# Lag products in four column quarters, and some weight low parts on VectorE, in the first stage of a one-core encoder kernel

## What was changed

Four column quarters, and low parts on VectorE.

Before, the eight lag products of a step all went to the same 32 columns of the array (PSUM partitions 0 to 31), side by side in a PSUM bank, with the two terms of each sum next to each other in the order. After, each direction and pair has 32 columns of its own (partitions 0, 32, 64, 96), and the order takes the first term of all four, then the second. The copy, the completion and the store of the rows follow this layout: two copies of 64 partitions, one multiply-add in place of two, and one addition. VectorE's completion no longer waits for the store of the step before; the copy still does.

The low parts of tiles 8 to 29 move from GpSimd to VectorE, at fixed places between the parts of its S5 steps, and the loads of tiles 9 to 29 are issued at fixed groups, later than before. At group 21 the queue then no longer holds a weight load ahead of the first load of `ut`. Two small loads of `d_skip` and two small additions come in ahead of the S5 tables.

```diff
                 def lag_store(b):
                     sp.wait_ge(row_copy, 2 * (b + 1))
                     sp.wait_ge(row_done, b + 1)
-                    sp.dma_start(d["lagrow"][4 * b:4 * b + 4].rearrange("(j g) c n -> (g c) j n", j=2),
-                                 rows[:, :, :, :].rearrange("p j l c -> p j (l c)")).then_inc(lag_out, 16)
+                    sp.dma_start(d["lagrow"][4 * b:4 * b + 4].rearrange("q c n -> (q c) n"),
+                                 rows[:, :, :].rearrange("p l c -> p (l c)")).then_inc(lag_out, 16)
...
-                for a in range(2):
+                for a in range(4):
                     sp.dma_start(dsk[a * GC:(a + 1) * GC, 0:G5 - a], d["d_skip"][:, a:G5]).then_inc(s5_in, 16)
...
                 for n in range(NG):
-                    while nxt < NW and nxt - 2 <= order[n][0] and n >= 6:
+                    while nxt <= LATE and nxt - 2 <= order[n][0] and n >= 6:
                         w_load(nxt)
                         nxt += 1
...
                         lag_load((n - LEAD) // PER)
+                    if nxt > LATE and n == 3 * nxt - 5 and nxt < NW:
+                        w_load(nxt)
+                        nxt += 1
...
                 for n in range(6, NG):
-                    while nxt < NW and nxt - 1 <= order[n][0]:
+                    while nxt < LATE and nxt - 1 <= order[n][0]:
                         w_lo(nxt)
                         nxt += 1
...
-                    for to, at in ((slice(0, 7), slice(TC, 2 * TC - GC)), (slice(8, 15), slice(GC, TC))):
-                        act.activation(rows[:, :, to, :].rearrange("p j l c -> p j (l c)"),
-                                       pk[0:2 * GC, :].rearrange("p (j n) -> p j n", j=2)[:, :, at], ACT.Copy).then_inc(row_copy, 1)
+                    for to, dr, at in ((slice(0, 8), 1, slice(0, TC)), (slice(8, 15), 0, slice(GC, TC))):
+                        act.activation(rows[:, to, :].rearrange("p l c -> p (l c)"), pk[64 * dr:64 * dr + 64, at], ACT.Copy).then_inc(row_copy, 1)
...
                 def lag_rows(b):
                     dve.wait_ge(row_copy, 2 * (b + 1))
-                    k4 = pk[0:2 * GC, :].rearrange("p (j n) -> p j n", j=2)
                     if b:
-                        dve.wait_ge(lag_out, 16 * b)
                         dve.wait_ge(row_done, b)
-                    for j in range(2):
-                        dve.scalar_tensor_tensor(mid[:, j, :], ident2[:, :], dsk[:, 4 * b + 2 * j:4 * b + 2 * j + 1], k4[:, j, 0:GC],
-                                                 ALU.mult, ALU.add).then_inc(mid_done, 1)
-                    dve.wait_ge(mid_done, 2 * (b + 1))
-                    tt(rows[:, :, 7, :], mid[:, :, :], k4[:, :, 2 * TC - GC:2 * TC], ALU.add).then_inc(row_done, 1)
+                    dve.scalar_tensor_tensor(mid[:, :], ident4[:, :], dsk[:, 4 * b:4 * b + 1], pk[0:64, 0:GC],
+                                             ALU.mult, ALU.add).then_inc(mid_done, 1)
+                    dve.wait_ge(mid_done, b + 1)
+                    tt(rows[:, 7, :], mid[:, :], rows[:, 7, :], ALU.add).then_inc(row_done, 1)
...
+                def w_lo(k):
+                    dve.wait_ge(whi_done, k + 1)
+                    a, b, c = wlo[k % 2][:, :, :], wraw[:, :, :], whi[k % 2][:, :, :]
+                    if tiles[k][0] == "za":
+                        a, b, c = grouped(a), by_group(b), grouped(c)
+                    tt(a, b, c.bitcast(F32), ALU.subtract).then_inc(wlo_done, 1)
+
+                def weights(n):
+
+                    k = (n + 2) // 3
+                    if n % 3 == 1 and LATE <= k < NW:
+                        w_lo(k)
...
                 for b in range(NB):
+                    first = LEAD + PER * b
                     if b + 1 < NB:
                         inputs(b + 1)
+                    weights(first)
                     rotate(b, 0)
                     if b + 1 < NB:
                         outputs(b + 1)
+                    weights(first + 1)
                     rotate(b, 1)
+                    weights(first + 2)
                     scan(b)
                     unrotate(b)
+                    weights(first + 3)
                     if b + 1 < NB:
                         lag_rows(b + 1)
                         turns(b + 1)
+                weights(LEAD + PER * NB)
...
-                    for j in range(2):
+                    for x in range(2):
                         for dr in range(2):
-                            for x in range(2):
-                                mm = pe.matmul(pk[0:2 * GC, (2 * j + dr) * TC:(2 * j + dr + 1) * TC], bbd[b % 2][:, x, dr, j, :],
+                            for j in range(2):
+                                at = 64 * dr + 32 * j
+                                mm = pe.matmul(pk[at:at + 2 * GC, 0:TC], bbd[b % 2][:, x, dr, j, :],
                                                cp[b % 2][:, x, dr, j, dr * GC:dr * GC + TC], start=(x == 0), stop=(x == 1),
                                                skip_group_check=True)
```

More of the change, by code:

```diff
@@ L200, in even_front @@
     PER = 4
+    LATE = 8
     w = d["e_w_in"].rearrange("(k p) n -> p k n", p=P)
@@ L231, in even_front @@
         gcol = s.sb("gcol", [P, KT])
-        dsk = s.sb("dsk", [2 * GC, G5])
-        ident2 = s.sb("ident2", [2 * GC, GC])
+        dsk = s.sb("dsk", [4 * GC, G5])
+        ident4 = s.sb("ident4", [4 * GC, GC])
         ss = [s.sb(f"ss{u}", [P, 4]) for u in range(4)]
@@ L244, in even_front @@
         wt = s.sb("wt", [P, 4, TC])
-        rows = s.sb("rows", [2 * GC, 2, 15, GC])
-        mid = s.sb("mid", [2 * GC, 2, GC])
+        rows = s.sb("rows", [4 * GC, 15, GC])
+        mid = s.sb("mid", [4 * GC, GC])
         area = s.sb("area", [P, 36 * NC + 1024 + 2304 + 1024])
@@ L556, in _ @@
                 done = catch_up(4, done)
-                act.wait_ge(s5_in, 80)
+                act.wait_ge(s5_in, 112)
                 act.activation(small[:, 3, :], small[:, 2, :], ACT.Exp).then_inc(sin_out, 1)
@@ L646, in sm @@
                     return keep[:, :] if k == 15 else small[:, k, :]
-                dve.wait_ge(s5_in, 80)
+                dve.wait_ge(s5_in, 112)
                 dve.wait_ge(sin_out, 1)
-                link(tt(ident2[:, :], ident[0:2 * GC, 0:GC], ident[0:2 * GC, GC:2 * GC], ALU.add))
+                link(tt(ident4[:, :], ident[0:4 * GC, 0:GC], ident[0:4 * GC, GC:2 * GC], ALU.add))
+                for k in (2, 3):
+                    link(tt(ident4[:, :], ident4[:, :], ident[0:4 * GC, k * GC:(k + 1) * GC], ALU.add))
                 link(dve.tensor_scalar(sm(0), sm(0), -1e-4, None, ALU.min))
```

## The computation

```python
u_a, z_a, c_q, c_kv, k_rope, z_b = _split(h @ w_in, EVEN_SPLITS)
g = jax.nn.gelu(_s5(u_a, lam_re, lam_im, log_dt, b_re, b_im, c_re, c_im, d_skip))
...
# _s5: 64 groups of 16 channels, 64 states each
y = uf * d_skip.astype(F32)
for d in range(2):
    ...
    bu = jnp.einsum('blgc,gpc->blgp', ug, b_bar)
    xs = _diag_scan(lam_bar, bu, reverse=(d == 1))
    y = y + jnp.real(jnp.einsum('blgp,gcp->blgc', xs, c)).reshape(bsz, L, W)
```

## Where the time went without the edit

| | us |
|---|---|
| median of 3 runs | 3352.53 (3351.24 to 3352.66) |
| the profiled execution, its own time | 3351.49 |
| its span in the profile | 3349.9 |
| TensorE (PE) matmuls busy | 3254.7 (97%) |
| TensorE weight loads (PEld) busy | 2708.5 (81%) |
| VectorE (DVE) busy | 1666.9 (50%) |
| ScalarE (ACT) busy | 1426.9 (43%) |
| GpSimd (POOL) busy | 661.5 (20%) |
| mean DMA rate | 110 GB/s |

### Its profile

One profiled execution on the slowest core, in us unless ns is written; L12 is line 12 of the kernel. 1 busy time (PEld: TensorE's weight loads), 2 busy tenths in 40 slices (PEclk: granted clock), 3 DMA queues, 4 the chain that ended last, 5 costly groups with the idle time before them and its releaser, 6 DMA issues. The chain is left out here.

```text
span 3349.9 us, 44180 instructions
## 1 busy us (share of the span) xinstructions
PE 3254.7 (97%) x16472; PEld 2708.5 (81%) x16472; DVE 1666.9 (50%) x3113; ACT 1426.9 (43%) x2567; POOL 661.5 (20%) x458
## 2 busy tenths in 40 slices
PE   7999999999799999999999999999999999999999
PEld 6788888877588888788878888888888888887887
DVE  4899999836655565531223223232222523666311
ACT  5233232233466666520134535556445325664200
POOL 4212122122201111023221111011110212331231
PEclk9999999999899999999999999999999999999999
DMA  5333333367521111353333232232323344445521
GB/s 134 89 83 101 86 94 91 87 189 242 178 60 39 48 53 40 91 173 106 108 120 108 78 125 72 92 116 78 115 70 95 117 174 163 133 135 176 173 91 61
DMA packets 431620, 367.07 MB, mean 110 GB/s; under 512 B 76984, under 2 KB 367288, under 8 KB 431408
## 3 DMA queue, kind: packets, MB, share of 16 engines
q1 hardware_dynamic: 346400, 270.64, 28.0%
q10 hardware_dynamic: 85008, 93.61, 8.0%
HBM read 237.29 MB, written 126.86 MB: 109 GB/s over the span
## 5 line engine op out<-in xcount | busy, mean ns | idle before, releaser
L2787 ACT ACTIVATE eow_w1raw<-of_ring 128x512 f32<-128x512 f32 x218 | 126.7, 596 | 397.5 <-PE of_ring L3188 394.7
L879 PE MATMUL ef_ring<-ef_hhi,ef_whi 128*128 128x512 f32 x720 | 288.8, 401 | 1.9 <-issue 1.0
L881 PE MATMUL ef_ring<-ef_hhi,ef_wlo 128*128 128x512 f32 x720 | 281.3, 391 | 0.0
L880 PE MATMUL ef_ring<-ef_hlo,ef_whi 128*128 128x512 f32 x720 | 281.1, 390 | 0.0
L405 POOL TENSOR_TENSOR ef_wlo<-ef_wraw,ef_whi 128x1024 fp32r<-128x1024 f32 x29 | 86.1, 2970 | 482.4 <-ACT ef_whi L454 482.4
L3014 DVE SCALAR_TENSOR_TENSOR of_state<-of_state,of_small,of_tv 128x256 f32<-128x256 f32 x64 | 56.1, 877 | 242.0 <-ACT of_tv L2849 239.8
L879 PEld LDWEIGHTS ef_ring<-ef_hhi,ef_whi 128*128 128x128 f32 x720 | 135.5, 188 | 41.5 <-issue 14.7
L516 ACT ACTIVATE ef_stage<-ef_ring 128x512 f32<-128x512 f32 x90 | 53.5, 594 | 266.7 <-PE ef_ring L881 266.5
L881 PEld LDWEIGHTS ef_ring<-ef_hhi,ef_wlo 128*128 128x128 f32 x720 | 135.5, 188 | 29.3
L880 PEld LDWEIGHTS ef_ring<-ef_hlo,ef_whi 128*128 128x128 f32 x720 | 135.8, 189 | 26.1
L2704 POOL TENSOR_TENSOR eo_w0lo<-of_wraw,eo_w0hi 128x1024 fp32r<-128x1024 f32 x27 | 66.7, 2469 | 453.1 <-ACT eo_w0hi L2741 453.1
(11 more groups left out here) (663 smaller groups left out, 9403.0 us busy)
## 6 DMA issues: line engine op xcount, KB each, us to landing
of_wraw<-o_w_in SPq DMA_DIRECT2D x53, 512.0 KB, 3.9
ef_wraw<-e_w_in SPq DMA_DIRECT2D x29, 512.0 KB, 4.1
s_tmo<-eow_w1raw ACTq DMA_DIRECT2D x48, 256.0 KB, 2.3
ow_raw<-s_yt SPq DMA_DIRECT2D x18, 512.0 KB, 5.3
ow_raw<-o_w_out SPq DMA_DIRECT2D x16, 512.0 KB, 5.3
s_uc<-ef_stage ACTq DMA_DIRECT2D x24, 256.0 KB, 2.6
ef_ut<-s_uc SPq DMA_DIRECT2D x16, 384.0 KB, 4.1
s_za<-ef_stage ACTq DMA_DIRECT2D x24, 256.0 KB, 2.4
```

The source lines that it names most:

```text
L879: pe.matmul(out, ah, hhi[:, f, tc], start=(f == 0), stop=False)
L880: pe.matmul(out, ah, hlo[:, f, tc], start=False, stop=False)
L881: mm = pe.matmul(out, al, hhi[:, f, tc], start=False, stop=(f == KT - 1))
L2787: act.activation(stage[i % 4][:, :], ring[i % 3][:, :] if i else start.first, func, scale=GK ** -0.5 if name == "q" else 1.0).then_inc(eva ...
```

## On the chip

The kernel now needs 0.77% less time.

The kernel after takes 3324.64 us (median of 4 runs, 3324.08 to 3328.5), the kernel before 3351.89 us (median of 4): a ratio of 0.9923, with a 95% interval of 0.991 to 0.9935. That is 27 us less by the medians, and 22 to 30 us by the interval. The forecast was 3337 us, with a range of 3329 to 3348: the direction was right, the gain was larger than the range allowed.

The account below looks back on a forecast made before the run. The prediction took TensorE to bound the S5 steps, busy 508.88 of 510 us, with VectorE close behind. Lag products (13 us) and the lost 2.82 us wait summed to about -16 us: 3337 us, range 3329 to 3348.

Parts of the forecast that it names:

- the lag term: TensorE's 16 lag matmuls per S5 step: 1.0 to 1.2 us instead of 1.93, about 13 us over 16 steps.
- The wait ahead of the first chunk inputs: TensorE's 2.82 us wait for the first chunk inputs' data should go, blocked behind a weight load awaiting a low part.
- VectorE had to become lighter: VectorE in S5: 22 subtractions cost 29 us, 40 us come back from GpSimd's interference; some 10 us lighter.
- The way to the other side: Little GpSimd interference comes back; VectorE bounds S5 at 31 us a step, kernel near 3366 us; slower had chance 0.08.

## Review

### Why the direction was right and the gain was underrated

**The main cause.** The kernel gained 27 us (3351.89 to 3324.64) because TensorE, which was busy for all but 2.8 us of the S5 steps, lost 1.29 us of lag products in each of 16 steps, 20.6 us, and one wait of 2.8 us, and because VectorE was relieved enough to follow. The sum of 23.4 us lies within the 22 to 30 us of the interval, and the traces show 22.9 us of it between the first and the last lag product (484.1 against 461.2 us). The parts do not add up when taken alone: the column quarters alone gained 4.5 us; the low parts of the weights (the subtractions of 1024 elements) moved to VectorE and the later weight loads alone 3.3 us; both together 27.

**The step that failed: the size of the lag term.** The prediction took TensorE's chunk inputs, which alternate between two column halves, as the pattern for lag products in four column quarters, and put the 16 lag matmuls at 1.0 to 1.2 us instead of 1.93, 0.8 us a step, 13 us in all. They took 0.65 us and released the next group 1.29 us earlier, 20.6 us in 16 steps (the steps themselves got 1.25 us shorter, 20.1 us in all). The assumption "as if two ran at once" was right for two column ranges: with the lag products in two, they took 1.07 us. With four ranges four ran at once. An estimate from the kernel before would have come close: one range takes 1.93 us with matmuls 0.11 us apart, so about 0.2 us are fixed, and the four matmuls of a quarter need 0.44 us more. The term is 7.6 us too small. With it put right the sum is 23.4 us and the forecast 3329 us, the lower edge of the stated range; the measured 3324.64 us is another 4.5 us lower, and no run here shows where those come from.

**The wait ahead of the first chunk inputs: right.** The prediction said that 2.8 us would go, because the load of `ut` stood behind a weight load that waited for a low part. With the subtractions moved, the loads reordered and the lag products left in one range, the steps together got 2.8 us shorter (484.1 to 481.3 us) and no more. What the prediction did not see is what this wait is worth once the lag products are shorter: with the lag products in four quarters, and the subtractions and loads as before, it grew to 4.4 us, and the lower clock behind it cost another 2.5 us.

**VectorE had to become lighter: right, and it decided the outcome.** The forecast was that each of the 22 GpSimd subtractions moved gives back about 1.8 us of VectorE's time and costs 1.3 us there, so that VectorE ends some 10 us lighter. With the subtractions moved and the loads reordered, and nothing else, VectorE's busy time fell by 11.6 us (1666.9 to 1655.3). These are VectorE's groups from 160 to 640 us, the kernel before first, the kernel after second (busy us, mean ns behind the bar):

```profile
L798 DVE TENSOR_TENSOR ef_area<-ef_pv,ef_area 128x382 f32<-128x382 f32 x120 | 58.3, 548 | 11.2 <-PE ef_pv L921 8.6 <-DVE ef_area L739 0.8 <-issue 0.4
L801 DVE TENSOR_TENSOR ef_area<-ef_area 128x382 f32<-128x382 f32 x60 | 38.1, 677 | 0.0
L739 DVE TENSOR_TENSOR ef_area<-ef_area 128x512 f32<-128x512 f32 x30 | 26.0, 908 | 0.0
```

```profile
L803 DVE TENSOR_TENSOR ef_area<-ef_pv,ef_area 128x382 f32<-128x382 f32 x125 | 60.7, 547 | 11.2 <-PE ef_pv L943 8.5 <-DVE ef_area L744 1.8
L806 DVE TENSOR_TENSOR ef_area<-ef_area 128x382 f32<-128x382 f32 x62 | 31.4, 548 | 0.0
L845 DVE TENSOR_TENSOR ef_wlo<-ef_wraw,ef_whi 128x1024 fp32r<-128x1024 f32 x21 | 31.4, 1496 | 0.0
L744 DVE TENSOR_TENSOR ef_area<-ef_area 128x512 f32<-128x512 f32 x30 | 19.3, 685 | 0.0
```

The additions with both inputs in SBUF fell from 677 to 548 and from 908 to 685 ns. The products whose one input comes from PSUM (`ef_pv`) stayed at 548 and 547 ns; in the kernel before 14 of them ran beside a GpSimd subtraction for more than half of their time, and none took over 557 ns. The Trainium skill, in "SBUF — State Buffer", section "Who interferes with whom", says that VectorE and GpSimd share a pair of SBUF ports, and that a VectorE operation with two SBUF inputs contends with a GpSimd operation that reads SBUF, while one with a single SBUF input (outside the modes that use both ports) does not. This trace agrees, with those numbers. The moved subtraction took 1.22 us in the median but 1.50 on average, above the 1.3 forecast; the 22 of them took 32.6 us. Since VectorE still ended 11.6 us lighter, each one moved gave back about 2.0 us, more than the 1.8 forecast. That the two errors nearly cancel is luck.

How thin the margin is can be read from the busy times from 210 to 570 us (VectorE's is the third number behind 360.00). The kernel after comes first; second is the kernel that differs from it only in that the subtractions stay on GpSimd:

```profile
210.00:570.00 360.00, 360.00 (x2211) 286.89 (x2211) 352.32 (x571) 119.34 (x221) 48.47 (x47) 1.00 0.34 95
```

```profile
210.00:570.00 360.00, 353.77 (x2144) 281.70 (x2143) 351.15 (x536) 116.50 (x216) 86.55 (x63) 1.00 0.32 92
```

A step takes TensorE 31.4 us after the change, from one step's lag products to the next's. VectorE's work in it is 30.7 us (352.32 of 360 us). In the second kernel a step took 32.2 us on average (11 steps from 203.99 to 558.07 us), and VectorE's work in it was 31.4 us (351.15 of 360 us), as much as TensorE needs. Since VectorE also idles a little between dependent operations, it could not follow: TensorE waited for it for 7.1 us, and the kernel took 3336.83 us. Some 0.7 us a step decide. The prediction reckoned with steps of 30 us before the change, which was the length of the windows in which it had read the busy times; the steps were 32.6 us. Its comparison of the two engines goes by shares and does not depend on that.

One place where it shows, in the kernel with the lag products in four quarters, and the subtractions and loads as before: the two additions of L741 stand beside a GpSimd subtraction and take 3.58 us, where two such additions took 1.28 us in the kernel before without one beside them; the rotation of the chunk inputs (L800) starts late, and TensorE waits 2.00 us for the buffer that the rotation reads.

```profile
423.30 2.60 POOL L406 TENSOR_TENSOR ef_wlo<-ef_wraw,ef_whi 128x1024 fp32r<-128x1024 f32 x1 [22.16 <-ACT ef_whi L455]
...
423.56 3.58 DVE L741 TENSOR_TENSOR ef_area<-ef_area 128x512 f32<-128x512 f32 x2
427.34 1.95 DVE L800 TENSOR_TENSOR ef_area<-ef_pv,ef_area 128x382 f32<-128x382 f32 x4 [0.20 <-DVE ef_area L741]
...
429.43 1.52 PE L940 MATMUL ef_pv<-ef_ut,ef_area 128*64 128x192 f32 x16 [2.00 <-DVE ef_area L800]
```

**The way to the other side did not happen.** The prediction's rival was that GpSimd's interference would not come back, that VectorE would need more than 31 us a step, and that the kernel would end near 3366 us. The interference did come back, and TensorE no longer waited for VectorE anywhere from 140 to 660 us.

**What stays open.** The medians differ by 27.3 us and the spans of the two profiled executions by 23.1. The difference of 4 us is in the runs without a profile of their own (3324.08 to 3324.68 us, against 3328.5 for the profiled one), and no trace here shows it. The change also shortened the completion of the lag rows on VectorE; no run has that part alone.

### What to carry to other kernels

When two engines are both nearly full in a stage (here 458.88 and 442.65 of 460 us), cutting one of them may gain little: a shorter TensorE step was worth 4.5 us alone, and 27 us together with a relief of VectorE and a new order of the loads that alone were worth 3. Price work on GpSimd also by what it does to VectorE's operations with two SBUF inputs; here it was cheaper to give VectorE the subtraction itself. Products with at most 32 output rows can go into four column ranges; here their time was that of the fullest range and some 0.2 us.

### What the runs showed of the hardware

- Matmuls of 32 columns and 128 rows ran side by side in as many column ranges as were used: 1.93, 1.07 and 0.65 us for 16 of them in one, two and four ranges. By the distance to the next group's start, 1.87 against 0.58 us, that is 3.2 times the pace. The Trainium skill, in "TensorEngine Tiling (Array Packing)", section "Theoretical Speedup", gives up to four times for a dimension of at most 32; the trace is in line with it.
- Four matmuls in a row to the same quarter, then four to the next, took as long (0.66 us) as an order that changes the quarter after every two. In strict order of start the first three of each quarter, 0.11 us each, would have held up the next quarter, and the 16 would have taken more than 1.3 us. The trace names no column range, so the order is taken from the source. The Trainium skill, in "TensorE: Matmul & The Clock Gate", section "The mechanism", says that matmuls start strictly in program order; this measurement does not agree, if the queue holds them in the order of the source, and it decides here.
- With a wait of 4.37 us ahead of the chunk inputs, their 16 matmuls then took 2.83 us instead of 1.52, at the lower of the two clock levels (1.2 instead of 2.4 GHz), and the granted clock was 0.89 over 160 to 190 us. With a wait of 2.82 us in the kernel before, it stayed at 1.00 over the same stretch. The length of the wait alone does not tell: in the kernel with the long wait two later waits of 2.00 us came ahead of chunk inputs of 2.64 us (at 623.32 us, lower clock) and of 1.52 us (at 429.43 us, full clock).

```profile
164.25 2.83 PE L940 MATMUL ef_pv<-ef_ut,ef_area 128*64 128x192 f32 x16 [4.37 <-issue]
```
